# Pooling on VectorE in an earlier stage, and the last output chunks regrouped around the second norm

**Profiler page.** How to read it: one execution, slowest core, us unless ns; L and a number is a source line. 1 busy time by engine, 2 the same in 40 slices (tenths; PEclk the granted TensorE clock), 3 DMA queues, 4 the chain that set the end, 5 groups by cost and what they waited for, 6 DMA issues and landing times.

```text
span 829.3 us, 10219 instructions; the slowest of 8 cores (823.9 to 830.3 us)
## 1 busy us (share of the span) xinstructions
PE 799.4 (96%) x4400; PEld 561.7 (68%) x4400; DVE 480.4 (58%) x352; ACT 422.5 (51%) x367; POOL 49.0 (6%) x83
## 2 busy tenths in 40 slices
PE   5999999999999999999999999999999999999996
PEld 5999979877889778785325666666666555555553
DVE  4763352524333216222147888888888777787786
ACT  5822143414234207331128767777677666656665
POOL 0020000011000115300002000000000000000001
PEclk9999999999999999999998999999999999999998
DMA  8856245355523553979997999999999999999993
GB/s 263 281 161 203 93 177 226 140 186 166 188 92 93 170 167 127 325 266 328 277 319 241 334 345 347 342 329 341 343 348 333 335 340 349 334 340 338 345 344 111
DMA packets 34827, 215.32 MB, mean 260 GB/s; under 512 B 4989, under 2 KB 5038, under 8 KB 15694
## 3 DMA queue, kind: packets, MB, share of 16 engines
q1 hardware_dynamic: 32126, 203.67, 72.2%
q0 software_dynamic: 2368, 10.46, 4.3%
q10 hardware_dynamic: 288, 0.55, 0.3%
HBM read 212.89 MB, written 1.78 MB: 259 GB/s over the span
## 4 chain that ended last, share of the span: by engine, by line
PE 71%; DMA 20%; DVE 3%; ACT 3%; POOL 3%; issue 1%; SPq 0%; DVEq 0%; ACTq 0%; POOLq 0%
PE psum L602 17%; PE psum L604 16%; PE psum L603 16%; DMA w_raw_low_place<-in_w_down 14%; PE psum L676 9%; DMA w_raw_low_place<-in_w_up 4%; PE psum L610 3%; PE psum L617 2%; PE psum L638 2%; DMA w_raw<-in_w 2%; DVE w_lo L575 1%; ACT w_hi L570 1%; PE psum L868 1%; PE psum L1142 1%; POOL tab L767 1%; PE psum L932 1%
## 5 line engine op out<-in xcount | busy, mean ns | idle before, releaser
L575 DVE TENSOR_TENSOR w_lo_in<-w_raw,w_hi_in 128x1536 fp32r<-128x1536 f32 (+3 forms) x57 | 94.2, 1661 | 141.9 <-ACT w_hi_in L570 141.7
L602 PE MATMUL psum<-w_hi_in,inputs_split 128*128 128x384 f32 (+4 forms) x432 | 149.5, 346 | 0.3 <-ACT general L1283 0.3
L570 ACT ACTIVATE w_hi_in<-w_raw 128x1536 fp32r<-128x1536 f32 (+3 forms) x57 | 79.5, 1405 | 132.8 <-PE psum L604 66.1
L604 PE MATMUL psum<-w_lo_in,inputs_split 128*128 128x384 f32 (+4 forms) x432 | 144.4, 335 | 0.0
L603 PE MATMUL psum<-w_hi_in,inputs_split 128*128 128x384 f32 (+4 forms) x432 | 144.4, 334 | 0.0
L602 PEld LDWEIGHTS psum<-w_hi_in,inputs_split 128*128 128x128 f32 (+2 forms) x432 | 76.3, 177 | 21.9 <-issue 19.2
L602 PE MATMUL psum<-w_hi,h_split 128*72 128x512 f32 x220 | 87.7, 399 | 1.5 <-DVE w_lo L575 0.9
L603 PE MATMUL psum<-w_hi,h_split 128*72 128x512 f32 x220 | 86.6, 394 | 0.0
L604 PE MATMUL psum<-w_lo,h_split 128*72 128x512 f32 x220 | 86.6, 394 | 0.0
L603 PEld LDWEIGHTS psum<-w_hi_in,inputs_split 128*128 128x128 f32 (+2 forms) x432 | 76.5, 177 | 3.0 <-issue 0.2
L604 PEld LDWEIGHTS psum<-w_lo_in,inputs_split 128*128 128x128 f32 (+2 forms) x432 | 76.3, 177 | 2.9
(11 more groups left out here) (291 smaller groups left out, 1236.0 us busy)
## 6 DMA issues: line engine op xcount, KB each, us to landing
w_raw<-in_w SPq DMA_DIRECT2D x47, 768.0 KB, 5.9
w_raw_high_place<-in_w_gate SPq DMA_DIRECT2D x9, 1024.0 KB, 20.7
w_raw<-in_w_down SPq DMA_DIRECT2D x9, 1024.0 KB, 19.0
w_raw_low_place<-in_w_gate SPq DMA_DIRECT2D x8, 1024.0 KB, 21.9
w_raw_high_place<-in_w_up SPq DMA_DIRECT2D x8, 1024.0 KB, 19.2
w_raw_low_place<-in_w_up SPq DMA_DIRECT2D x8, 1024.0 KB, 20.2
w_raw_low_place<-in_w_down SPq DMA_DIRECT2D x8, 1024.0 KB, 28.2
w_raw<-in_w_up SPq DMA_DIRECT2D x8, 1024.0 KB, 29.2
```

The costliest lines, as they stand in the source:

```text
L570: act.activation(w_hi[split_slot(i)][:, x], raw[raw_slot(i)][:, x], ACT.Copy).then_inc(whi_done, 1)
L575: dve.tensor_tensor(w_lo[split_slot(i)][:, x], raw[raw_slot(i)][:, x], w_hi[split_slot(i)][:, x].bitcast(F32), ALU.subtract).then_inc(wlo_ ...
L602: pe.matmul(out, a_hi_, b_hi_, start=first, stop=False, skip_group_check=True)
L604: return pe.matmul(out, a_hi_, b_lo_, start=False, stop=last, skip_group_check=True)
```

**Starting point.**

| what | before |
|---|---|
| median of 3 runs | 839.26 us |
| profiled execution: its own time | 832.23 us |
| span on the page (core spans 823.9 to 830.3 us) | 829.3 us |
| TensorE matmul busy | 799.4 us (96%) |
| VectorE, ScalarE, GpSimd busy | 480.4, 422.5, 49.0 us |
| SyncE's DMA queue | 203.67 MB, 72.2% of 16 engines' span |
| chain that ended last | PE 71%, DMA 20%, DVE 3%, ACT 3%, POOL 3% |

**Reference program.**

```python
def layer(x, ...):
    h = rmsnorm(x, norm1_g)
    proj = h @ w_in                        # 2048 -> qa ka va | ub | qc kc vc rc ga
    out_a = dilated_attention(qa, ka, va)  # 6 heads x 128
    # pooling: 4 groups x 128 channels, trailing means over 2/4/8/16 tokens minus the token,
    # then a 128x128 map for each group and a scale for each channel
    u_ext = concat([pool_buf, ub])
    pooled = concat([(csum_end - csum_start) / count for w in (2, 4, 8, 16)]) - ub
    out_b = einsum('btgc,gcd->btgd', pooled, w_pool) * pool_scale
    # gated linear attention: 4 heads, d_k 96, d_v 192
    oc, S_new = gla(qc, kc, vc, log_sigmoid(ga @ w_gate2 + b_gate) / 16, S0)
    out_c = oc * rsqrt(mean(oc * oc) + EPS) * gla_norm_g * silu(rc)   # gla_norm_g: 192 values, the same for each head
    x = x + concat([out_a, out_b, out_c]) @ w_o                       # 2048 x 2048
    h2 = rmsnorm(x, norm2_g)
    f = silu(h2 @ w_ffn_gate) * (h2 @ w_ffn_up)                       # 2048 -> 5632
    return x + f @ w_ffn_down
# then a final rmsnorm; keys, values, pooling rows and states are outputs as well
```

**Patch.** Pooling's additions move from GpSimd to VectorE and, with the transposes ahead of them and the maps after them, from the `vc1` stage into the `vc0` stage. All three now use PSUM bank 5, so that two of the gate products wait for ScalarE's copies out of that bank. The output chunks get other raw buffers and another order of loading. The last four output chunks become one group, in which the first two turns of the second norm stand between the column halves; the other two turns stand behind the first feed-forward chunk. One more feed-forward chunk is split ahead of the norm. The GLA norm's gains are loaded once as 192 columns, earlier, and applied head by head.

```diff
-RAW_O = (20, 13, 5, 6, 10, 12, 7, 8, 14, 15, 4, 3, 16, 17, 18, 19)
-RAW_FF = (20, 5, 6, 11, 10, 12, 7, 8, 9, 4, 3)
+RAW_O = (20, 13, 5, 6, 10, 14, 15, 16, 17, 18, 19, 4, 12, 3, 7, 8)
+RAW_FF = (20, 5, 11, 6, 10, 9, 4, 12, 3, 7, 8)
+SPLIT_AFTER = (6, 8, 10)
...
-                b = before(split_slot, i) if i < N_IN else N_IN + (9, 13, 15)[i - N_FFN0] if i < N_FFN0 + 3 else i - 3
+                b = before(split_slot, i) if i < N_IN else N_IN + SPLIT_AFTER[i - N_FFN0] if i < N_FFN0 + 3 else i - 3
...
-            for i in (N_IN + 1, N_IN - 3, N_IN - 2, *range(N_IN + 2, N_IN + 6), N_IN - 1, *range(N_IN + 6, N_CHUNKS)):
+            for i in (N_IN + 4, N_IN + 12, N_IN + 1, N_IN - 3, N_IN - 2, N_IN + 2, N_IN + 3, N_IN - 1, N_IN + 14, N_IN + 15,
+                      N_IN + 5, N_IN + 6, N_IN + 11, N_IN + 13, *range(N_IN + 7, N_IN + 11), *range(N_FFN0, N_CHUNKS)):
                 load(sp, i)
...
# GpSimd: pooling leaves, the gains are loaded early
-            (the pooling steps, moved as they are to pool_steps on VectorE below)
+            pool.wait_ge(do_t, 1)
+            pool.dma_start(gn[0:MINE, :], bass.AP(gain_c.tensor, gain_c.offset, [[0, MINE], [1, DV]])).then_inc(gla_in, 16)
...
-            pool.dma_start(gn[0:MINE, :].rearrange("p (h v) -> p h v", h=HC),
-                           bass.AP(gain_c.tensor, gain_c.offset, [[0, MINE], [0, HC], [1, DV]])).then_inc(gla_in, 16)
...
-            pool.tensor_tensor(rc[0:MINE, :], rc[0:MINE, :], gn[0:MINE, :], ALU.mult).then_inc(gr_done, 1)
+            for h in range(HC):
+                x = slice(DV * h, DV * h + DV)
+                pool.tensor_tensor(rc[0:MINE, x], rc[0:MINE, x], gn[0:MINE, :], ALU.mult).then_inc(gr_done, 1)
...
# TensorE, vc0 stage
+            def u_turn():
+                pe.wait_ge(own_ev, 2)
+                pe.wait_ge(d_c, 6)
+                for g in range(NPOOL):
+                    mm = pe.transpose(psum[:, 5, MINE_U * g:MINE_U * g + MINE_U], u_tok[0:MINE_U, P * g:P * g + P],
+                                      ident[0:MINE_U, 0:MINE_U])
+                mm.then_inc(u_tr, 1)
+            def pool_maps():
+                pe.wait_ge(z_ev, 1)
+                pe.wait_ge(pl_done, 2 * NPOOL)
+                pe.wait_ge(pl_in, 32)
+                for g in range(NPOOL):
+                    mm = pe.matmul(psum[:, 5, MINE * g:MINE * g + MINE], wp[:, g, :], pooled[:, g, :], start=True, stop=True)
+                mm.then_inc(pl_mm, 1)
             def gates(t):
                 if t == 0:
...
+                    pe.wait_ge(u_ev, 3)
+                if t == 2:
+                    pe.wait_ge(pl_sc, 1)
...
-            by_tokens(pe, "vc0", 1, TILES, ALL, None, values_of(0, 1, 2, 3))
+            by_tokens(pe, "vc0", 1, TILES, ALL, None, values_of(0, 1, 2, 3) | {4: u_turn})
             gates(0)
             gates(1)
-            by_tokens(pe, "vc0", 2, TILES, ALL, None, values_of(4, 5, 6, 7))
+            by_tokens(pe, "vc0", 2, TILES, ALL, None, values_of(4, 5, 6, 7) | {4: pool_maps})
             gates(2)
             gates(3)
...
# TensorE, last output chunks
+            def h2_turn(q):
+                pe.wait_ge(x1_done, 4 + q + 1)
+                if q == 3:
+                    pe.wait_ge(n2, 1)
+                bank = (6, 7, 5, 6)[q]
+                for k in range(4):
+                    mm = pe.transpose(psum[:, bank, MINE * k:MINE * k + MINE], x1[0:MINE, 512 * q + P * k:512 * q + P * k + P], ident[0:MINE, 0:MINE])
+                mm.then_inc(h2_tr, 1)
+            def o_chunks_last(*ks):
                 for k in ks:
                     pe.wait_ge(*arrived(N_IN + k, 0))
                     mm = row_quads(pe, N_IN + k, mix_whole[:, k, :], False, k == KT - 1)
+                mm.then_inc(o_bank, 1)
+                for k in ks:
+                    mm = row_pair(pe, N_IN + k, 0, mix_whole[:, k, :], False, k == KT - 1)
+                mm.then_inc(o_bank, 1)
+                for k in ks[0:2]:
+                    row_pair(pe, N_IN + k, 1, mix_whole[:, k, :], False, False).then_inc(w_used, 1)
+                h2_turn(0)
+                h2_turn(1)
+                for k in ks[2:4]:
+                    row_pair(pe, N_IN + k, 1, mix_whole[:, k, :], False, k == KT - 1).then_inc(w_used, 1)
...
-            o_chunks(12, 13)
-            o_chunks_back(14, 15)
-            for q in range(4):
-                (the four turns, into banks 4 to 7)
+            o_chunks_last(12, 13, 14, 15)
+            def last_turns():
+                h2_turn(2)
+                h2_turn(3)
...
-            ffn_in("gate", 0, 4)
+            ffn_in("gate", 0, 4, last_turns)
...
# ScalarE
+            act.wait_ge(u_tr, 1)
+            (three copies into upx and ups, u_ev; from the vc1 stage)
             split_high(act, END["vc0"])
+            act.wait_ge(pl_mm, 1)
+            for g in range(NPOOL):
+                ins = act.activation(mix_whole[:, MIX_B + g, :], psum[:, 5, MINE * g:MINE * g + MINE], ACT.Copy, scale=gcol[:, KT + g:KT + g + 1])
+            ins.then_inc(pl_sc, 1)
...
-            split_high(act, N_FFN0 + 1)
+            split_high(act, N_FFN0 + 2)
...
# VectorE
             split_low(dve, AT["vc0", 3])
+            pool_steps()
             gate_out(0)
             gate_out(1)
...
             for n in range(4):
+                if n == 2:
+                    gained(0)
+                    gained(1)
                 dve.wait_ge(o_bank, 2) if n < 2 else dve.wait_ge(w_used, N_FFN0)
...
-            for q in range(4):
-                gained(q)
-            split_low(dve, N_FFN0 + 1)
+            gained(2)
+            gained(3)
+            split_low(dve, N_FFN0 + 3)
```

More of the change, by code:

```diff
@@ L307, in build @@
         qkT = area(2, HC, MINE)
-        area(NPOOL, MINE)
+        gn = area(DV)
         eb = area(CK, base=azb)
@@ L318, in build @@
         s0 = area(CV, base=azb - 5 * CK)
-        gn = area(CV)
         oc = area(CV, base=azb)
@@ L752, in _ @@
                     pool.dma_start(cring[:, c % 2, :], cache_v[c - 2 * HA]).then_inc(c_in[c % 2], 16)
[L754 to L777, removed]
+            pool.wait_ge(do_t, 1)
+            pool.dma_start(gn[0:MINE, :], bass.AP(gain_c.tensor, gain_c.offset, [[0, MINE], [1, DV]])).then_inc(gla_in, 16)
             pool.wait_ge(g_done, 3)
-            pool.wait_ge(pl_done, 2 * NPOOL)
             r = PRE_ROWS[3]
@@ L1025, in _ @@
             decode_out_turn()
[L1027 to L1030, removed]
             def suffix_sums(t, bank):
@@ L1046, in next_sums @@
                 suffix_sums(t, bank)
[L1048 to L1054, removed]
             def own_sums():
@@ L1073, in _ @@
             by_tokens(pe, "vc1", 0, TILES, ALL, GLA_FREE(vc_ev, 4))
-            by_tokens(pe, "rc1", 0, OWN_T, (3,), [(u_ev, 3)])
+            by_tokens(pe, "rc1", 0, OWN_T, (3,), [(z_ev, 4)])
             by_tokens(pe, "vc1", 1, TILES, ALL)
@@ L1077, in _ @@
             pe.wait_ge(a_done, 2)
-            pool_maps()
             pe.wait_ge(z_ev, 5)
             suffix_sums(0, 5)
-            pe.wait_ge(pl_sc, 1)
             suffix_sums(1, 4)
@@ L1113, in o_chunks_back @@
             def o_chunks_back(*ks):
-                last = ks[-1] == KT - 1
+                for k in ks:
+                    pe.wait_ge(*arrived(N_IN + k, 0))
+                    row_quads(pe, N_IN + k, mix_whole[:, k, :], False, False)
+                for k in ks:
+                    row_pair(pe, N_IN + k, 0, mix_whole[:, k, :], False, False)
+                    row_pair(pe, N_IN + k, 1, mix_whole[:, k, :], False, False).then_inc(w_used, 1)
[8 more added lines that the diff above has]
+            def o_chunks_last(*ks):
                 for k in ks:
@@ L1172, in _, with ffn_in @@
             o_chunks_back(10, 11)
-            o_chunks(12, 13)
-            o_chunks_back(14, 15)
-            for q in range(4):
[L1177 to L1182, removed]
+            o_chunks_last(12, 13, 14, 15)
+            def last_turns():
+                h2_turn(2)
+                h2_turn(3)
+            def ffn_in(kind, j, bank, after_first=None):
                 for q in range(4):
@@ L1195, in ffn_in @@
                     mm.then_inc(w_used, 1)
+                    if q == 0 and after_first:
+                        after_first()
             def ffn_turn(j):
@@ L1370, in _ @@
             act.activation(gaT[0:RANK, GA_AT[3]:GA_W], psum[0:RANK, 4, 0:GA_W - GA_AT[3]], ACT.Copy).then_inc(ga_T, 1)
+            split_high(act, END["vc0"] - 1)
+            act.wait_ge(u_tr, 1)
+            uT = psum[:, 5, 0:NPOOL * MINE_U].rearrange("p (g t) -> p g t", g=NPOOL)
+            act.activation(upx[:, :, PBUF:PBUF + OWN], uT[:, :, PRIOR:PRIOR + OWN], ACT.Copy).then_inc(u_ev, 1)
+            act.activation(upx[:, :, 0:PBUF], uT[:, :, PRIOR - PBUF:PRIOR], ACT.Copy).then_inc(u_ev, 1)
+            act.activation(ups[:, :, PBUF:PBUF + DEC], uT[:, :, PRIOR + OWN:MINE_U], ACT.Copy).then_inc(u_ev, 1)
             split_high(act, END["vc0"])
+            act.wait_ge(pl_mm, 1)
```

(41 more changed lines are left out.)

**Effect.** New time over old: 1.0118, so slower.

The changed kernel takes 850.19 us against 840.44 us of the kernel before (medians); the ratio is 1.0118, with a 95% interval of [1.0077, 1.0158].

The account below looks back on a forecast made before the run. The prediction took weight transfers to bound the feed-forward stage, TensorE close behind. Two fewer chunks landed cost 6 us, an earlier restart and no dip give back about 6: 838.5 us, no change that matters, range 832.5 to 844.

Parts of the forecast that it names:

- What binds: Feed-forward stage: bound by the weights' transfer, TensorE close behind; TensorE's speed alone moves the end little.
- The late buffers: Sixth to eighth feed-forward chunks wait for GLA turn, output chunks 11 and 12; seven landed against nine, costing 6 us.
- an earlier restart and no dip give back about 6: Weight transfers around 430 to 445 us: resuming earlier and losing the slow stretch offsets the 6 us of two fewer chunks.
- the old dip: Transfers of the kernel before fell to 260 GB/s at 437 to 445 us; claimed to vanish.
- Chunks 4 and 12 in the slack: Loading queue: output chunks 4 and 12 and the GLA gains move into stretches where the queue is slack; no separate size.
- TensorE in the vc0 stage: First and third gate products wait for ScalarE, about 2.5 us together; TensorE still reaches the output product some 1 us earlier.
- The clock fall that was named as possible: In the vc0 stage, the two added waits perhaps bring a clock fall of their own; no size given.
- TensorE at the norm: Second norm: removing TensorE's 1.3 us wait, and most of a stretch at clock 0.70, gains 5 us.
- The odds: Whole kernel: faster by over 0.5%: 0.31; within 0.5%: 0.52; slower by over 0.5%: 0.17.
- The sum of the transfers: Weight stream into the feed-forward stage: two fewer chunks cost 6 us, about 6 us are given back.
- the other side: Rival: the end follows TensorE's start more than transfers; about 7 us off, 832 us; faster by over 0.5%: 0.31.

**Why the prediction was wrong.**

The time was forecast at 838.5 us, within noise of before; it is 850.19 us, slower by 1.2%. **The main cause is the assignment of raw buffers.** Of the 16 output chunks (0 to 15), chunks 5 to 10 now sit in buffers that no feed-forward chunk is loaded into, and chunks 11 to 15, the last to be used, sit in the five buffers that the seventh to eleventh feed-forward chunks need. SyncE's queue therefore stops, the DMA share falls to 0.71, 0.33 and 0.36 between 410 and 437 us, and the feed-forward stage, which is bound by transfers at 340 GB/s, never gets the bytes back. It was shown by holding back just those five loads in a kernel with the old buffers (and with pooling where it was before): it went from 0.9979 to 1.0103 of the time before, with TensorE equally busy during the hole.

- *What binds.* That transfers bind the feed-forward stage and TensorE's start counts for little was right. With the regrouped turns and the short load of the gains alone, TensorE began that stage 2.7 us sooner, counted from its first output product, and without the stretch at a clock of 0.70; the kernel took 832.19 against 833.14 us.
- *The late buffers.* They were named, and two chunks fewer at about 430 us (seven landed, against nine before) was right as a difference: by 430 us six had landed, against eight before (the seventh at 430.9, the ninth before at 431.7 us). From 312 to 430 us the changed kernel moved 2.4 MB less, 6.9 us at 340 GB/s where 6 were forecast. **The step that failed is the next one: "an earlier restart and no dip give back about 6".** The next load went out at 433.0 us, not 430: in the regrouped last chunks the second half of output chunk 12, which frees that buffer, stands behind the first halves of all four. The kernel before kept loading at 310 GB/s from 430 to 437 us, the changed one at 102, so 1.5 MB more were lost there. Where the old dip had been, at 437 to 455 us, the changed kernel moved 296 against 289 GB/s, although its DMA share was 0.99 (why so slowly was not traced): 0.1 MB back, 0.4 us in place of the 6 forecast. Together, before rounding, that is the 3.7 MB, or 10.9 us, by which the stream was behind at 455 us, where the forecast had it level.
- *Chunks 4 and 12 in the slack.* That these output chunks would load in a slack stretch failed: they were issued at 329.3 and 329.9 us, behind input chunks that had to wait for their buffers until 328.5 us, 7.6 us later than before. From 312 to 330 us the DMA engines moved 29 GB/s in place of 127. Pooling's move brings this, with the old plan of buffers too (25 GB/s); by 390 us those bytes had been made up in both cases. For the gains it held: from 374 to 390 us the engines moved 328 in place of 201 GB/s.
- *TensorE in the vc0 stage.* The two waits for ScalarE that pooling's new place brings, put at 2.5 us, measured 1.8 us. The clock fall that was named as possible came (0.86 from 290 to 312 us, after 1.00 before) and was not in the sum. From the end of the block's second quarter to the third gate product it took 18.5 us, 13.6 before, the moved transposes and maps (some 1.6 us) included. So TensorE reached the output product at 377.41 instead of 374.38 us, where 1 us earlier was forecast (1.1 us of this difference was there ahead of the new waits). The move of pooling accounts for 0.4%: 1.0019 of the time before with it and 0.9979 without, both with the old buffers.
- *TensorE at the norm.* The gain was put at 5 us. From the first output product to the first feed-forward product it was 62.4 us before and 58.9 after, 3.5 us less, and the stretch at a clock of 0.70 behind it was gone. The step is right, and off the path that sets the end.
- *The odds.* The sum of the transfers was taken as even on two estimates that nearly cancelled, and the chances leaned to faster. (The 7 us of the other side, an end that follows TensorE's start, are also more than the terms give: 3 and 5 us won less 2.5 lost are 5.5.) An idle stretch in the stream that binds had been worked out; its time should have been charged in full unless a row showed where it is won back.

The 0.4% of pooling's move are some 3.3 us. With the old buffers, TensorE took 89.4 us with it and 87.4 us without from the end of the second quarter of the `vc0` block to the first output product, and the feed-forward loads that wait for output chunks went out 1.8 us later (the sixth at 410.5 after 408.7 us, the tenth at 423.6 after 421.8). That this delay is how some 2 us of the 3.3 are lost is argued, not tested, and the rest was not traced.

**What to carry to other kernels.**

Where a later stage is bound by its stream of weights, judge a plan of buffers by the time at which each of that stage's loads can be issued: give the first loads the buffers whose contents are used first, and let the contents used last sit in buffers that the stage doesn't need soon. A saving on an engine that isn't what the stage waits for is worth little (here TensorE's start 2.7 us sooner went with 0.2%), and bytes that the stream falls behind ahead of such a stage are charged nearly in full (here 2.9 MB, 8.6 us at 340 GB/s, went with some 10 us). A load moved to the front of a list isn't early if the queue, which issues in order, is already held by an older load.

**What was not expected of the hardware.**

The old load of the GLA gains, 216 KB with each value fetched again for each head, took 18.1 us to land, and the weights moved slowly beside it: from 374 to 390 us the DMA engines had a share of 0.97 and moved 201 GB/s.

```profile
general<-in_gain_c POOLq DMA_DIRECT2D x1, 216.0 KB, 18.1
```

With the load cut to 54 KB and moved to a place ahead of this stretch, and the same buffers and order, they moved 337 GB/s at 1.00 there, 2.2 MB more in 16 us. Even that brought only 0.2% together with the regrouped turns. The loads landed sooner (the second feed-forward chunk 5.3 us after its issue, 16.7 us before), but the next could be issued no sooner, since the queue waited until TensorE had used an output chunk: the second to fourth feed-forward chunks went out at 392.3, 399.1 and 399.5 us, after 390.8, 397.6 and 397.9 us before. So the share fell from 0.99 and 0.98 to 0.79 and 0.87 between 390 and 410 us.
